# The two block products of a triangular inverse reordered among filler matmuls, on eight cores

### What is the reference?

```python
def wkv_scan(S0, r, w, k, v, a, b):
    def step(S, inp):
        r_t, w_t, k_t, v_t, a_t, b_t = inp
        sa = jnp.einsum("bhij,bhj->bhi", S, a_t)
        S = S * w_t[:, :, None, :] + sa[..., None] * b_t[:, :, None, :] + v_t[..., None] * k_t[:, :, None, :]
        y = jnp.einsum("bhij,bhj->bhi", S, r_t)
        return S, y
    ...
def mem_kv(mem, g_mem, w_k, w_v):
    B, M, _ = mem.shape
    h = rms_norm(mem, g_mem)
    return ((h @ w_k).reshape(B, M, N_XHEADS, XHEAD_DIM),
            (h @ w_v).reshape(B, M, N_XHEADS, XHEAD_DIM))
```

### Which lines change?

The first round of block products goes ahead of the first three parts of the fills, `fill(0)`. The sums of the memory's squares come directly behind those three parts, ahead of the first gram. The second round is cut into two halves of 64 products by pairs of heads, with two parts of the fills behind each; the two engines that take its result wait for both halves. The fills' plan changes so that in all as many parts are done by the end of the grams as before: 3, then 2, 2, 2, 2, 1, 1 in place of 4, 1, 1, 2, 1, 1 (line `FILL_PLAN[1] +=` sets the first of these six). No operation is added or taken away but for one semaphore increment.

```diff
--- before.py
+++ after.py
@@ -164,7 +164,7 @@
 FILL_PARTS = [(f + i, k, 1) for f in range(0, N_VALUES, 2) for k0 in (0, KT // 2) for i in range(2) for k in range(k0, k0 + KT // 2)]
 FILL_PARTS += [(f, k, 2) for f in range(N_VALUES, N_FILL) for k in range(0, KT, 2)]
 
-FILL_PLAN = [N_BEFORE] + [5, 1, 1, 2, 1, 1] + [1, 1, 1, 2] + [2] * (3 * NC - 1) + [0]
+FILL_PLAN = [N_BEFORE] + [2, 2, 2, 2, 1, 1] + [1, 1, 1, 2] + [2] * (3 * NC - 1) + [0]
 FILL_PLAN[1] += len(FILL_PARTS) - sum(FILL_PLAN)
 assert len(FILL_PLAN) == 3 + 2 * NP + 3 * NC and min(FILL_PLAN) >= 0
 F_GRAM, F_VALUE, F_GAP = 1, 3 + NP, 3 + 2 * NP
@@ -825,31 +825,32 @@
                         for p in range(NP) for o, n in ((HS * (c % 2), n) for c, _, n, _ in heads())]
 
 
-            fill(0)
             pe.wait_ge(inv_turned, 1)
             pe.wait_ge(glu_ready, 1)
             for p, top, low, n, at in blocks():
                 ins = mm(ps[low, p // 2, at], past[top, p, n, BS:HS], inv_t[top, p, n, :])
             ins.then_inc(corner_done, 1)
+            fill(0)
+            pe.wait_ge(mem_added, 3)
+            mm(ps[:, 4, 0:MEM], const("ones"), mem_sq[:, 0])
+            for m in range(2):
+                ins = mm(ps[:, 4, MEM + m:MEM + m + 1], mem_sq[:, 0, P * m:P * m + P], const("ones")[:, 0:1])
+            ins.then_inc(mem_summed, 1)
             fill(F_GRAM)
             pe.wait_ge(s_ready, 1)
             pe.wait_ge(bonus_taken, 1)
             chunk_grams(NP)
             fill(F_GRAM + 1)
-            pe.wait_ge(mem_added, 3)
-            mm(ps[:, 4, 0:MEM], const("ones"), mem_sq[:, 0])
-            for m in range(2):
-                ins = mm(ps[:, 4, MEM + m:MEM + m + 1], mem_sq[:, 0, P * m:P * m + P], const("ones")[:, 0:1])
-            ins.then_inc(mem_summed, 1)
-            fill(F_GRAM + 2)
             pe.wait_ge(corner_v, 1)
             pe.wait_ge(corner_a, 1)
             pe.wait_ge(inv_turned, 2)
             pe.wait_ge(mem_rooted, 1)
-            for p, top, low, n, at in blocks():
-                ins = mm(ps[top, 4 + p // 2, at], corner[low, p, n, :], inv[low, p, n, BS:HS])
-            ins.then_inc(inv_done, 1)
-            fill(F_GRAM + 3)
+            for half in range(2):
+                for p, top, low, n, at in blocks():
+                    if p // 2 == half:
+                        ins = mm(ps[top, 4 + half, at], corner[low, p, n, :], inv[low, p, n, BS:HS])
+                ins.then_inc(inv_done, 1)
+                fill(F_GRAM + 2 + half)
             pe.wait_ge(inv_v, 1)
             pe.wait_ge(inv_a, 1)
             chunk_grams(NP + 1)
@@ -1148,7 +1149,7 @@
             link_a(go(value_root[:, :], value_root[:, :], ACT.Exp, scale=-0.5))
             go(mem_root[:, :], mem_root[:, :], ACT.Exp, scale=-0.5).then_inc(mem_rooted, 1)
             take_fills(0, F_GRAM + 3)
-            act.wait_ge(inv_done, 1)
+            act.wait_ge(inv_done, 2)
             go(flat_inv[lower[1], :, BS:HS], ps[lower[1], 4:6, :].rearrange("p b (m s) -> p (b m) s", s=BS), ACT.Copy).then_inc(inv_a, 1)
             take_fills(F_GRAM + 3, F_VALUE)
             act.wait_ge(gates_biased, 2)
@@ -1494,7 +1495,7 @@
             blocks_to_rows(quarter(0, 0), 0)
             take_gram(NP, mem_gram)
             blocks_to_rows(quarter(1, 0), 0).then_inc(inv_turned, 1)
-            dve.wait_ge(inv_done, 1)
+            dve.wait_ge(inv_done, 2)
             V.tensor_copy(flat_inv[upper[1], :, BS:HS], ps[upper[1], 4:6, :].rearrange("p b (m s) -> p (b m) s", s=BS)).then_inc(inv_v, 1)
             for p in range(1, NP):
                 take_gram(NP + p, mem_gram)
```

### What did one profiled run look like?

The page is one execution under the profiler, slowest core; times in us unless marked ns, Lnnn a source line. Parts: engine busy times, 40 slices in busy tenths (PEclk is TensorE's granted clock), DMA queues, the critical chain, the costliest instruction groups (busy, mean ns, idle before and its releaser), DMA issues.

```text
span 416.4 us, 7537 instructions; the slowest of 8 cores (411.9 to 416.4 us)
## 1 busy us (share of the span) xinstructions
PE 369.8 (89%) x3119; PEld 214.1 (51%) x3119; DVE 268.4 (64%) x607; ACT 106.8 (26%) x207; POOL 22.2 (5%) x33
## 2 busy tenths in 40 slices
PE   0799999999899599699999999998999899999675
PEld 0598888788444135465578886433353333343112
DVE  0533586675899986385622322388857997989952
ACT  1460364544437002251112300202222311011002
POOL 4000000000200044100000001100000000000000
PEclk9999999999999899899999999899999999999999
DMA  7988821112399996089995336999986999999980
GB/s 188 282 214 208 211 84 50 53 50 59 115 279 311 319 248 178 3 256 251 273 319 179 102 102 171 294 327 299 333 293 174 300 299 323 326 327 327 329 276 39
DMA packets 45218, 91.32 MB, mean 219 GB/s; under 512 B 2976, under 2 KB 25648, under 8 KB 44672
## 3 DMA queue, kind: packets, MB, share of 16 engines
q1 hardware_dynamic: 43472, 82.20, 65.0%
q0 software_dynamic: 1424, 8.06, 6.8%
q10 hardware_dynamic: 288, 0.58, 0.4%
HBM read 89.78 MB, written 1.05 MB: 218 GB/s over the span
## 4 chain that ended last, share of the span: by engine, by line
PE 70%; DMA 15%; DVE 8%; issue 3%; ACT 2%; SPq 0%; DVEq 0%
PE ps L600 16%; PE ps L624 11%; PE ps L805 8%; PE ps L801 7%; PE ps L609 6%; DMA w_slot<-in_w_down 5%; DMA w_one<-in_w_down 4%; PE ps L640 3%; DMA w_slot<-in_w_in 3%; DMA x_fm<-in_x_win 3%; PE ps L668 2%; DVE smp_sum L1602 2%; PE ps L902 2%; PE ps L914 1%; PE ps L881 1%
## 5 line engine op out<-in xcount | busy, mean ns | idle before, releaser
L600 PE MATMUL ps<-x_fm,w_slot 128*128 128x257 f32 x288 | 68.0, 394 | 12.8 <-DVE x_fm L1282 12.8
L600 PEld LDWEIGHTS ps<-x_fm,w_slot 128*128 128x128 f32 x288 | 55.9, 197 | 23.2 <-issue 13.3
L805 PE MATMUL ps<-w_slot,mem_fm 128*128 128x512 f32 x64 | 33.5, 642 | 1.0 <-issue 1.0
L640 PE MATMUL ps<-w_slot,h_own 128*64 128x512 f32 x96 | 23.9, 623 | 4.2 <-DMA w_slot<-in_w_in 4.2
L1450 DVE SCALAR_TENSOR_TENSOR conv_y<-glu_t,prm,conv_y 128x64 f32<-128x64 f32 x120 | 26.8, 274 | 0.0
L801 PE MATMUL ps<-mem_fm,w_more 128*128 128x256 f32 x96 | 23.9, 392 | 0.0
L624 PE MATMUL ps<-w_slot,t_own 128*64 128x512 f32 (+1 forms) x108 | 23.4, 567 | 0.0
L1602 DVE SCALAR_TENSOR_TENSOR smp_sum<-w_slot,t_smp,smp_sum 128x512 f32<-128x512 f32 (+1 forms) x34 | 22.1, 714 | 0.0
L624 PE MATMUL ps<-w_more,t_own 128*64 128x512 f32 (+1 forms) x96 | 20.5, 569 | 0.0
L1548 DVE TENSOR_TENSOR state<-ps,state 128x256 f32<-128x256 f32 x8 | 3.4, 424 | 25.5 <-PE ps L915 25.5
L1295 DVE TENSOR_TENSOR ext<-ps,x_root 128x514 f32<-128x514 f32 x9 | 6.2, 690 | 20.2 <-PE ps L600 16.9
(11 more groups left out here) (358 smaller groups left out, 641.5 us busy)
## 6 DMA issues: line engine op xcount, KB each, us to landing
w_slot<-in_w_in SPq DMA_DIRECT2D x38, 512.0 KB, 9.3
w_more<-in_w_gate_up SPq DMA_DIRECT2D x12, 512.0 KB, 9.0
w_slot<-in_w_gate_up SPq DMA_DIRECT2D x9, 512.0 KB, 7.4
w_slot<-in_w_v SPq DMA_DIRECT2D x8, 512.0 KB, 7.8
w_slot<-in_w_down SPq DMA_DIRECT2D x8, 512.0 KB, 19.6
w_slot<-in_w_o_x SPq DMA_DIRECT2D x7, 512.0 KB, 9.1
w_more<-in_w_k SPq DMA_DIRECT2D x6, 512.0 KB, 12.5
w_more<-in_w_down SPq DMA_DIRECT2D x6, 512.0 KB, 19.7
```

Of the source, the lines that this page charges most:

```text
L600: ins = mm(ps[:, bank + a, 0:HALF], w[:, k, :], x_fm[:, k, HALF * a:HALF * a + HALF], start=(k == 0), stop=(k == KT - 1))
L640: mm(ps[head(a), bank, 0:HW], h_own[:, k, :], slot(b + k)[:, HW * a:HW * a + HW], start=(k == 0), stop=(k == KT - 1))
L805: ins = mm(fill_out(f), mem_fm[:, k, P * m:P * m + P], slot(B_V + k)[:, HW * a:HW * a + HW], start=(k == 0), stop=(k == KT - 1))
```

### How fast was the old version?

| | us |
|---|---|
| median of 3 runs | 437.83 |
| lowest and highest of the 3 | 417.74, 438.61 |
| the profiled execution | 418.19 |
| its span, slowest core | 416.4 |
| spans of its eight cores | 411.9 to 416.4 |
| TensorE busy, share of the span | 369.8 (89%) |
| VectorE busy | 268.4 (64%) |
| ScalarE busy | 106.8 (26%) |
| chain that ended last: TensorE, DMA, VectorE, issue | 70%, 15%, 8%, 3% |

### Faster or slower?

The kernel now needs 0.79% less time.

| | before | changed |
|---|---|---|
| median of 13 runs, us | 417.74 | 413.41 |
| lowest of the 13, us | 415.34 | 412.29 |
| ratio, 95% interval | | 0.9921, [0.9893, 0.9949] |
| profiled execution, us | 418.19 | 413.41 |
| mean span of its eight cores, us | 414.2 | 408.4 |

The ratio compares undisturbed runs alone, while the medians count all 13 of each kernel. By the ratio the change takes about 3.3 us off (0.0079 of 417.7), by its interval 2.1 to 4.5.

A forecast was written before the change was run, and what follows sets the result against it. TensorE's own sequence was taken to bound the kernel between 153 and 177 us. 418 - 2.0 (waits) - 2.5 (second round) = 413.5 us, 8 times in 10 between 408.5 and 418.5.

The forecast's parts named there:

- The stop is the supply of instructions: Second round of block products: its 2.52 us stop read as instructions coming too slowly for 256 short ones in a row.
- the second round's term: Stop of 2.52 us plus 1.4 us of slow fills behind it: 3.9 us in full, about 2.5 us counted.
- fear that the first round would inherit the stop: First round now follows other short matmuls and may stop itself; so only about half of 3.9 us was counted.
- The first round moved ahead: Front of the stretch: inputs ready, other banks written, so the first round runs inside TensorE's wait for ScalarE; 0.98 us won.
- The two later waits: Waits ahead of the first gram (0.36 us) and the second round (0.67 us), to vanish with the corner some 4 us sooner.
- the front: Terms outside the second round's stop: waits of 0.98, 0.36 and 0.67 us removed, 2.0 us together.
- That it carries to the end: Gain lasts to kernel end: DMA waits for the same product at 167 to 177 us, and tail releases all move along.

### Why the time was met, and two terms of the sum were not

**The main cause.** The gain of 3.3 us (ratio 0.9921) comes from the second round of block products. Before, TensorE stopped inside it on all eight cores, for 1.6 to 3.0 us, 2.28 us in the mean, and then ran the fills behind it at a granted clock of 0.57 to 0.81 at 172 to 177 us. From the end of the round to the next gram it took 3.36 us, where 1.84 us are needed at full clock. With the round in two halves and fills between, the stops are 0.09 us in the mean and the clock stays at 1.0. That is 2.19 + 1.52 = 3.7 us. Splitting the round and moving nothing ahead of it but one part of the fills gave a ratio of 0.9946 [0.9905, 0.9988]; keeping everything of the change but the split gave 0.998 [0.9947, 1.0012]. The second interval holds 1 and the first does not, but they overlap from 0.9947 to 0.9988. The stretch from the gate products to the second memory gram, a mean over the cores of one execution each, has the same order: 22.69 us before, 21.28 without the split, 19.73 with the split alone, 19.54 with the whole change. So has the mean of the eight cores' spans over the runs that these two ratios use: 411.6 us before, 409.9 without the split, 408.7 with the split alone. So the split alone is shown to give most of the gain. The rest of the change is worth something on the mean core too: without the split the stop was already down from 2.28 to 0.86 us.

**The stop is the supply of instructions: right, and shown for the long stops.** The prediction took the stop for instructions that come too slowly. With 64 instructions added at the very start of TensorE's program, the stop left the second round and stood behind the first, 1.26 to 4.07 us on all cores. Its place also follows the count. Before it came behind 108 matmul records of the round on all eight cores. On core 0 a stop of 0.41 us in the first gram came 254 records of matmuls and weight loads earlier. With the split alone one part of the fills fewer stands ahead (4 instructions, 2 pairs of weight load and matmul) and two parts stand between the halves (4 pairs); on the five cores that stopped, it came behind 42 of the second half, and 64 + 4 + 42 = 110 = 108 + 2. In the one core of the changed kernel that still stopped (core 7), two parts fewer stand ahead, and it came behind 44 records of the second half, 64 + 4 + 44 = 112 = 108 + 4:

```profile
163.02 1.22 PE L851 MATMUL ps<-inv,corner 32*32 32x32 f32 x64
164.17 1.98 PE L805 MATMUL ps<-w_slot,mem_fm 128*128 128x512 f32 x4
166.09 0.94 PE L851 MATMUL ps<-inv,corner 32*32 32x32 f32 x44
167.72 0.53 PE L851 MATMUL ps<-inv,corner 32*32 32x32 f32 x20 [0.69 <-issue]
168.18 1.98 PE L805 MATMUL ps<-w_slot,mem_fm 128*128 128x512 f32 x4
```

The DMA queues of the kernel before show the carrier: the first line is the page, for the whole execution, the second the stretch from 169.4 to 170.0 us on core 0 (packets, MB, share of 16 engines).

```profile
q8 instruction: 24, 0.39, 0.4%
```

```profile
q8 instruction: 1, 0.02, 17.4%
```

24 packets of 0.39 MB in all are 16 KB each. TensorE's 6,238 records over 24 packets are 260 instructions to a packet, an estimate that takes this queue for TensorE's; one round, 128 matmuls and 128 weight loads in 2.2 us, is about as many, and so are the 254 between the two stops of core 0. The packet of the stop began at 169.99 us, at the end of that stretch, and took 1.67 us (17.4% of 16 engines in 0.6 us), so it ended at 171.66; the stop began at 170.55 and ended at 173.07, 1.41 us behind the packet. On all eight cores before, the stop ended 1.24 to 1.56 us behind the end of such a packet, on the five with the split alone 1.22 to 1.56 us, and with the added instructions 1.26 to 1.57 us on seven and 0.69 us on one. The Trainium skill, "Runtime: NRT & Kernel Launch", section "Instruction fetch mechanics", has the same block, 16 KiB or 256 instructions, and says that crossing its boundary is mostly hidden. The trace agrees on the block (16 KB, some 260 records); on the cost the measurement decides, 2.28 us in the mean here. Why the packet came so late, with the DMA engines nearly idle (3 GB/s in that slice), is open, and so is what TensorE waits for in the 1.2 to 1.6 us behind it.

The short stops of the changed order fit less well. Without the split, the count asks for a stop behind record 112. It came there on three cores; on the five others stops of 0.14 to 0.91 us in all came between records 67 and 105, and only on two of the eight cores did the stop end 1.2 to 1.6 us behind a packet. On core 7 of the changed kernel it ended 2.80 us behind. What made these is not shown.

**The size of the second round's term: too small.** For the stop and the slow fills behind it the prediction read 3.9 us in full from one core and counted 2.5, for fear that the first round would inherit the stop. It didn't: the trace shows no stop in the first round on any core, and the term was worth 3.7 us. The fear wasn't idle: with the 64 instructions added, the stop stood right behind the first round.

**The first round moved ahead: wrong.** The prediction held that its inputs are ready when TensorE comes to it, so that it hides the 0.98 us wait for ScalarE. In the one core that it read, VectorE's solve ended 1.09 us ahead of the gate products, behind which TensorE now comes to the round. But on five of the eight cores of that same trace the solve ended behind them, by up to 2.72 us and by 0.67 us in the mean of all. After the change the first round waited for the solve on every core, 0.23 to 3.51 us, 1.92 us in the mean. The three parts of fills that used to cover this now stand behind it. Four cores then lost their clock as well: on the slowest the round took 3.64 us in place of 2.23, and six fill records 4.37 in place of 2.81. The Trainium skill, "TensorE: Matmul & The Clock Gate", section "Part 1: The HAM clock gate", says that the throttled state is the default and that activity releases it; the trace agrees, 0.58 at 153 to 161 us on that core behind an idle stretch and 1.0 afterwards. In place of the 0.98 us that were to be won, the wait grew by 0.94 us and the low clock cost 1.28 us, together 2.2 us in the mean. The two later waits did go away on every core, and they were worth 0.61 + 0.67 = 1.3 us in the mean, as the first of them, 0.36 us on the core that was read, was up to 1.89 us on another. With the fills put back ahead of the first round the kernel took the same time, ratio 0.9922 [0.9888, 0.9957]: the wait for the solve goes, and with it the low clock of the first round, but the gram waits 1.78 us for VectorE in the mean.

**The sum.** 2.0 us for the front and 2.5 us for the second round were forecast. Measured are a loss of about 0.9 us in front (1.3 - 2.2), 3.7 us behind, and some 0.4 us that the prediction did not count, mainly the pace of the second round around its stop: 3.15 us over the stretch. So that 413.5 us was met at 413.41 is luck in two ways: the front was 2.9 us too high and the second round 1.2 us too low, which cancels in part, and the forecast counted from 418 us, while the ratio sets 416.7 us beside 413.41. The gain itself was forecast as 4.5 us and came out at 3.3 us.

**That it carries to the end: right.** The stretch is 3.15 us shorter and the kernel 3.3 us. From the second memory gram to the end the mean core took 238.9 us before and 237.9 us after, and the tail of the DMA row stays at 300 to 338 GB/s up to its last two slices. That the last loads start from releases that all move along is not shown by this.

### What carries over to other kernels?

A stop of one engine with no wait shown, at the same count of records on every core, is worth looking for in the instruction stream: add some instructions far ahead, and see whether it moves. Here four long matmul records in the middle of 256 short instructions took the stop away on seven of eight cores, and 1.5 of the 3.7 us that this was worth lay behind the stop, where the clock had fallen. Before filler work is moved from ahead of a dependent step to behind it, compare the end of that step's input with TensorE's arrival on every core, not on one; the trace of the kernel before had the answer on five cores.

### What did the runs show of the hardware that was not expected?

The same 256 instructions in 2.2 us ran through in one place and met a stop in the next: before, the first round ran through on all cores and the second stopped on all; with 64 instructions added the long stop stood behind the first, with up to 4.07 us, and the second stopped for at most 0.29 us. Behind the stops of the kernel before the granted clock fell on all eight cores (0.57 to 0.81 at 172 to 177 us). The length of the stop alone does not tell whether it falls. With the split alone two cores stopped for 1.08 us each at the same record: one had a clock of 0.72 at 168 to 174 us, the other 1.0. A stop of 0.79 us in the round in one piece was followed by 0.70 for 5.6 us, one of 0.69 us in the split round by 1.0. No rule is taken from these.
